# First stage of a transformer block: projections from x cast without the norm's factor, the factor applied where PSUM is evicted

## The chip, the cores and the metric

The kernel runs on one Trainium2 chip, on its 8 cores, cores 0 to 3 on one die and 4 to 7 on the other. Each core has TensorE (PE), VectorE (DVE), ScalarE (ACT), GpSimd (POOL) and SyncE (SP, which issues most DMAs). Engines run on their own and meet at semaphores. The metric is the device time of the slowest core in microseconds; it is given as the median of several runs.

## The reference

One block of a network over 2048 tokens of 1024 channels: a mixer (stick-breaking attention, a gated linear recurrence and a gated spatial mix, side by side), a cross-attention to 256 memory tokens, and a convolutional gated feed-forward layer, each between norms. What the first stage computes is this, cut:

```python
def rmsnorm(x, g):                       # _rms: x * rsqrt(mean(x*x) + EPS)
    return _rms(x) * g
h = rmsnorm(x, norm_mix_pre)
q, k, v, xr, yg, su, sv = split(h @ w_in)          # widths 512 512 512 256 256 256 256
b_out = rg_lru(causal_dwconv(xr, ...)) * gelu(yg)
c_out = spatial_gating(gelu(su), gelu(sv), sg_norm, sg_w, sg_b)   # u * (w @ rmsnorm(v) + b)
```

## The kernel before, in words

Each core owns 256 tokens (plus 2 for a later convolution: T = 258) and computes everything for them alone. Tokens lie along the free dimension, and D = 1024 channels are KD = 8 tiles of 128 partitions. Earlier tokens come in 8 chunks of 256, nearest first; chunk 0 is the core's own. Every product of float32 matrices is made from high and low parts of both factors (fp32r, `hi` and the rest `lo`), three matmuls each (`products`, lines 167 to 169 of the profile): high by high, high by low, low by high.

The program is a row of stages, each in a `Place`, whose end is a barrier of all engines: a block that makes constants (`constants`: the identity, ones, and a DMA of all gain columns into `columns`), then `own_projections`, then `attention` (names that begin with `sb_`), then the rest.

In a stage each engine has a program written out by hand and runs it in order; there is no planner. `own_projections` projects the core's window of WIN = 384 tokens. SP loads the window `xT` in 8 slices into `own_x`, then 20 weight tiles of 512 KB: 10 "units" used once (`w_own`: four for q, four for yg and su, two halves for sv) and 10 "resident" tiles (`w_res`: for k, xr and v), which stay for all chunks, each unit alternating with a resident one. `Weights` runs a tile through: a raw slot, its high part by ScalarE (`hi`, L140), its low part by DVE (`lo`, L147), a wait of PE for both, and three slots of high and low parts for units.

Before the first product stands the norm: ScalarE squares the slices (L190), DVE adds pairs (L187), PE averages them by a matmul with ones (L612), ScalarE takes the root (L207), DVE inverts (L213), DVE and POOL multiply x by the factor (L234), ScalarE casts the product times the gain (L257) to `hi`, and DVE takes the rest (L262) as `lo`, tile `all_h`. `PARTS` are then the products with resident weights: four key tiles, two convolution inputs, two value tiles. The queries' parts are written to both halves of the partitions, by ScalarE (L490, L491) and DVE (L568).

Chunk 1 is loaded in this stage (`N1`, a `ChunkNorm`), squared (ScalarE), added (POOL), averaged (PE), inverted and multiplied by DVE (L348). Its cast into `hi` and `lo` (L984, L1079) is the first work of `attention`, where PE's first product waits for it. A chunk's first products there are a value tile of 24 matmuls, 512 columns wide, then the first scores (L1191).

Of the kernel before, what the change touches and what calls it, by code (L numbers as in the profile page):

```python
# [14 lines left out]
F32 = mybir.dt.float32  # L15
# [6 lines left out]
P = 128  # L22
# [86 lines left out]
class Weights:  # L109
# [6 lines left out]
    def __init__(self, nc, S, raw, whi, wlo):  # L116
        self.nc, self.RAW, self.SLOTS, self.raw, self.whi, self.wlo = nc, len(raw), len(whi), raw, whi, wlo
        self.raw_in = [S.sem(f"w_raw_in{s}") for s in range(self.RAW)]
        self.hi_ready, self.ready, self.used = S.sem("w_hi_ready"), S.sem("w_ready"), S.sem("w_used")
        self.to, self.unit_at, self.cast, self.rest, self.taken = [], [], 0, 0, 0  # L120
# [21 lines left out]
    def lo(self, dve, upto):  # L142
        while self.rest < min(upto, len(self.to)):
            u = self.rest
            (n, hi, lo, *free), self.rest = self.to[u], u + 1
            dve.wait_ge(self.hi_ready, u + 1)
            self.nc.vector.tensor_tensor(lo, self.raw[u % self.RAW][:, 0:n], f32(hi), ALU.subtract).then_inc(self.ready, 1)  # L147
# [119 lines left out]
def constants(nc, ctx, A):  # L267

    sb = lambda n, s, dt=F32: ctx.enter_context(nc.sbuf_tensor(n, s, dt))
    C = {"ident": sb("ident", [P, P]), "ones": sb("ones", [P, P]), "cols": sb("columns", [P, COLS]),  # L270
         "eps": sb("eps", [P, 1]), "halo_valid": sb("halo_in", [P, HALO])}
    made, in_place = nc.alloc_semaphore("const_made"), nc.alloc_semaphore("const_in")
    with nc.Block() as block:
        @block.sync
        def _(sp):
            sp.dma_start(C["cols"][:, :], A["cols"]).then_inc(in_place, 16)
            sp.dma_start(C["halo_valid"][:, :], A["halo_valid"][0].partition_broadcast(P)).then_inc(in_place, 16)
            sp.wait_ge(in_place, 32)

        @block.gpsimd  # L280
        def _(pool):
            nc.gpsimd.memset(C["ident"][:, :], 0.0).then_inc(made, 1)
            nc.gpsimd.memset(C["ones"][:, :], 1.0)
            nc.gpsimd.memset(C["eps"][:, :], EPS)
            pool.wait_ge(made, 1)
            nc.gpsimd.affine_select(out=C["ident"][:, :], in_=C["ident"][:, :], pattern=[[-1, P]],
                                    compare_op=ALU.not_equal, fill=1.0, base=0, channel_multiplier=1).then_inc(made, 1)
            pool.wait_ge(made, 2)
    return C
# [86 lines left out]
def own_projections(nc, PS, C, A, B, yg_d, sg_d):  # L376


    with Place(nc, "own") as S:
        x = S.sb("x", [P, KD, WIN])  # L380


        flat, n, RAW, SLOTS = x[:, :, :].rearrange("p k t -> p (k t)"), KD * P, 2, 3
        raw = S.sb("w_raw", [P, RAW, n])
        whi, wlo = S.sb("w_hi", [P, SLOTS, n], F32R), S.sb("w_lo", [P, SLOTS, n], F32R)
        W = Weights(nc, S, [raw[:, s] for s in range(RAW)] + B["early"] + [flat[:, s * n:(s + 1) * n] for s in range(2)],
                    [whi[:, s] for s in range(SLOTS)], [wlo[:, s] for s in range(SLOTS)])
        out = flat[:, 2 * n:2 * n + LT * T].rearrange("p (s t) -> p s t", t=T)
        VT = WIN // P
        su, mixed = S.sb("su", [P, LT, T]), S.sb("mixed", [P, LT, T])  # L390
        sv, gB = raw[:, 0, 0:VT * SG].rearrange("p (t c) -> p t c", c=SG), raw[:, 0, VT * SG:(VT + 1) * SG]
        wT = raw[:, 1, 0:SGG * P].rearrange("p (g t) -> p g t", t=P)
        bB, svq = flat[:, 0:LT * T].rearrange("p (m t) -> p m t", t=T), flat[:, LT * T:LT * T + SG]
        squares = flat[:, n:n + LT * T].rearrange("p (m t) -> p m t", t=T)
        NG = Norm(nc, S, C, "ng", [PS[:, 6]], T, squares, flat[:, n + LT * T:n + (LT + 1) * T].rearrange("p (o t) -> p o t", o=1),
                  ((0, LT),))
        ss, rt = S.sb("ss", [P, VT]), S.sb("rt", [P, VT])
        sg_in, sv_copied, sv_squared, sv_rooted, sv_inv, sv_normed, w_set = (S.sem(t) for t in (
            "sg_in", "sv_copied", "sv_squared", "sv_rooted", "sv_inv", "sv_normed", "w_set"))
        sg_mixed, biased, done, sg_scaled, sg_out = (S.sem(t) for t in ("sg_mixed", "biased", "done", "sg_scaled", "sg_out"))  # L400
        hi, lo = B["h"][:, 0], B["h"][:, 1]
        e, u1, d, eq, ln, pos = (S.sb(t, [P, LT]) for t in ("e", "u1", "den", "eq", "ln", "pos"))
        step, expd, lnd = S.sem("step"), S.sem("expd"), S.sem("lnd")

        added, SQ = S.sem("added"), 4
        squares = B["x"][:, :, :].rearrange("p k t -> p (k t)")[:, 0:SQ * WIN].rearrange("p (s t) -> p s t", t=WIN)
        N = Norm(nc, S, C, "n", [PS[:, 7]], WIN, squares, S.sb("R", [P, 1, WIN]), by_pairs=True)
        H = Normed(nc, S, C, "h", N, x, x, "mix_pre", hi, lo)
        N1 = ChunkNorm(nc, S, C, B)
# [1731 lines left out]
```

## Time and profile before

| | |
|---|---|
| median of 3 runs (lowest, highest) | 906.79 us (905.96, 930.87) |
| the profiled execution | 906.78 us |
| its span on the slowest core (core 5) | 905.0 us |
| spans of the 8 cores | 895.0 to 905.0 us |
| granted clock, by core | 0.932 to 0.961 |
| PE busy | 798.3 us, 88% of the span |
| DVE, ACT, POOL busy | 591.2, 491.0, 309.3 us |

The profile is of core 5. Its times begin with the first instruction of the span. Busy time of PE counts the time in which any matmul runs, so a slower clock shows as more busy time for the same matmuls; the granted clock is a share of 2.4 GHz. `[idle before <-releaser]` behind an instruction is the time for which its engine stood still ahead of it and the instruction that ended it.

### The profile page before, as it was taken

The page shows a single profiled execution, that of the slowest core. Times are in us where ns is not written, and L with a number is a line of the kernel's source. Part 1 is how long each engine was busy: PE and PEld are TensorE (multiplying, and loading weights), DVE is VectorE, ACT ScalarE, POOL GpSimd, SP SyncE. Part 2 cuts the span into 40 slices and gives each one's busy share as a digit, 9 for nine tenths or more (in the row PEclk, how much of TensorE's full clock was granted, in tenths as well). Part 3 has the DMA queues.
Part 4 walks back from the last instruction along what each step waited for, and adds up shares of the span by engine and source line. Part 5 has one row for each costly group of instructions (what it writes and reads, how often), then busy time and mean ns, then how long its engine had stood idle before and what let it go on. Part 6 is the DMA issues. An engine that isn't in the chain of part 4 may idle for free. (4 is left out here: it accounts for less than half of the span.)

```text
span 905.0 us, 18003 instructions; the slowest of 8 cores (895.0 to 905.0 us)
## 1 busy us (share of the span) xinstructions
PE 798.3 (88%) x5676; PEld 745.6 (82%) x5676; DVE 591.2 (65%) x973; ACT 491.0 (54%) x908; POOL 309.3 (34%) x384
## 2 busy tenths in 40 slices
PE   2796969999999999999887797979889899998993
PEld 0696859888988888898777687978789899998993
DVE  3874346778878788787767738576656555566444
ACT  4673146474757566675666735455445556665430
POOL 0111025363636353544532200010203788882002
PEclk9988889999999999999988899999998899999997
DMA  6681020102010100001121226423142455554631
GB/s 191 182 226 30 1 82 1 48 1 66 7 47 2 48 2 24 26 1 48 71 71 70 89 87 207 158 69 118 48 162 94 141 169 184 185 190 156 202 106 46
DMA packets 32537, 82.73 MB, mean 91 GB/s; under 512 B 3504, under 2 KB 16560, under 8 KB 32448
## 3 DMA queue, kind: packets, MB, share of 16 engines
q1 hardware_dynamic: 32256, 81.07, 28.3%
q8 instruction: 49, 0.80, 0.4%
q0 software_dynamic: 192, 0.53, 0.2%
q14 instruction: 40, 0.33, 0.1%
HBM read 79.49 MB, written 2.11 MB: 90 GB/s over the span
## 5 line engine op out<-in xcount | busy, mean ns | idle before, releaser
L140 ACT ACTIVATE all_res_whi<-all_res_raw 128x1024 fp32r<-128x1024 f32 (+1 forms) x100 | 110.4, 1108 | 87.5 <-PE PS L169 75.5
L167 PE MATMUL PS<-blk_h_hi,all_res_whi 128*128 128x258 f32 x480 | 143.9, 300 | 14.6 <-DVE blk_h_lo L1350 8.6
L168 PE MATMUL PS<-blk_h_lo,all_res_whi 128*128 128x258 f32 x480 | 141.2, 294 | 0.0
L169 PE MATMUL PS<-blk_h_hi,all_res_wlo 128*128 128x258 f32 x480 | 141.0, 294 | 0.0
L167 PEld LDWEIGHTS PS<-blk_h_hi,all_res_whi 128*128 128x128 f32 x480 | 97.3, 203 | 17.2 <-issue 17.1
L1090 DVE TENSOR_TENSOR_SCAN sb_stick<-sb_leave,sb_start 128x514 f32<-128x514 f32 (+1 forms) x71 | 93.0, 1310 | 22.0 <-ACT sb_leave L997 17.1
L154 POOL TENSOR_TENSOR all_res_wlo<-all_res_raw,all_res_whi 128x1024 fp32r<-128x1024 f32 x40 | 95.9, 2397 | 28.4 <-ACT all_res_whi L140 25.0
L168 PEld LDWEIGHTS PS<-blk_h_lo,all_res_whi 128*128 128x128 f32 x480 | 97.9, 204 | 0.2
L169 PEld LDWEIGHTS PS<-blk_h_hi,all_res_wlo 128*128 128x128 f32 x480 | 97.5, 203 | 0.0
L902 POOL COPY sb_left<-sb_stick 128x2 f32<-128x2 f32 (+1 forms) x71 | 17.6, 248 | 213.8 <-DVE sb_stick L1090 213.8
L167 PE MATMUL PS<-all_h_h,all_res_kw_hi 128*128 128x256 f32 x256 | 75.6, 295 | 1.2 <-ACT sb_u L948 1.2
L147 DVE TENSOR_TENSOR all_res_wlo<-all_res_raw,all_res_whi 128x1024 fp32r<-128x1024 f32 x44 | 55.8, 1274 | 30.1 <-ACT all_res_whi L140 29.9
L169 PE MATMUL PS<-all_h_h,all_res_kw_lo 128*128 128x256 f32 x256 | 73.2, 286 | 0.0
L168 PE MATMUL PS<-all_h_h,all_res_kw_hi 128*128 128x256 f32 x256 | 73.1, 286 | 0.0
L906 POOL TENSOR_TENSOR sb_take<-sb_stick 128x512 f32<-128x512 f32 (+1 forms) x71 | 70.8, 997 | 0.2 <-issue 0.2
L167 PE MATMUL PS<-all_res_vw_hi,all_h_h 128*128 128x512 f32 x128 | 51.7, 404 | 9.5 <-DVE all_h_h L1079 6.8
L167 PE MATMUL PS<-tail_big_ah,all_res_whi 128*128 128x256 f32 x176 | 51.0, 290 | 3.0 <-DVE all_res_wlo L154 2.1
L167 PEld LDWEIGHTS PS<-all_h_h,all_res_kw_hi 128*128 128x128 f32 x256 | 49.8, 195 | 2.2 <-issue 1.9
L168 PE MATMUL PS<-all_res_vw_lo,all_h_h 128*128 128x512 f32 x128 | 51.3, 400 | 0.0
L169 PE MATMUL PS<-all_res_vw_hi,all_h_h 128*128 128x512 f32 x128 | 51.1, 399 | 0.0
L168 PEld LDWEIGHTS PS<-all_h_h,all_res_kw_hi 128*128 128x128 f32 x256 | 49.8, 194 | 0.3
L169 PEld LDWEIGHTS PS<-all_h_h,all_res_kw_lo 128*128 128x128 f32 x256 | 49.7, 194 | 0.0
(332 smaller groups left out, 2473.3 us busy)
## 6 DMA issues: line engine op xcount, KB each, us to landing
all_res_raw<-w_up SPq DMA_DIRECT2D x44, 512.0 KB, 3.3
all_res_raw<-w_down SPq DMA_DIRECT2D x16, 704.0 KB, 4.9
all_res_raw<-w_kv SPq DMA_DIRECT2D x16, 512.0 KB, 4.5
all_x_x<-xT SPq DMA_DIRECT2D x7, 1024.0 KB, 6.1
all_res_raw<-w_out SPq DMA_DIRECT2D x8, 512.0 KB, 4.5
all_res_raw<-w_q SPq DMA_DIRECT2D x8, 512.0 KB, 3.2
all_res_raw<-w_o SPq DMA_DIRECT2D x8, 512.0 KB, 3.8
own_x<-xT SPq DMA_DIRECT2D x8, 192.0 KB, 6.1
```

The costliest lines, as they stand in the source:

```text
L140: self.nc.scalar.activation(hi, self.raw[u % self.RAW][:, 0:n], ACT.Copy).then_inc(self.hi_ready, 1)
L147: self.nc.vector.tensor_tensor(lo, self.raw[u % self.RAW][:, 0:n], f32(hi), ALU.subtract).then_inc(self.ready, 1)
L154: ops.tensor_tensor(lo, self.raw[u % self.RAW][:, 0:n], f32(hi), ALU.subtract).then_inc(self.ready, 1)
L167: nc.tensor.matmul(out, wh, xh, start=start, stop=False)
L168: nc.tensor.matmul(out, wh, xl, start=False, stop=False)
L169: return nc.tensor.matmul(out, wl, xh, start=False, stop=stop)
L902: nc.gpsimd.tensor_copy(left[0:n, slots[g][1], 0:q].unsqueeze(2), stick[0:n, g % 2, 0:q, 0:1])\
L906: nc.gpsimd.tensor_tensor(take[0:n, g % 2, 0:q], stick[0:n, g % 2, 0:q, 1:], stick[0:n, g % 2, 0:q, 0:CH], ALU.subtract).then_inc(weighed, 1)
L1090: nc.vector.tensor_tensor_scan(flat(stick[:, g % 2]), flat(leave[:, g % 2]), flat(start), 1.0, ALU.mult, ALU.add)\
```

## The change

The block of constants is gone: the columns' DMA is the first of `own_projections` on SP, and POOL makes identity, ones and EPS there. The window comes from an input of its own, `x_own`, laid out by partition, in four DMAs (`window`), two of the first weights between them. The order of units is now yg and su, the two halves for sv, then q; resident tiles have loads, slots and semaphores of their own (`R_`), issued by SP after the units.

`hi` and `lo` are cast from x times the gain (`cast`, `rest`), without the norm's factor. The squares are taken after them; DVE adds them up (`fold`), PE averages them in the middle of the first half for sv, and the factor R follows. It enters when a product leaves PSUM: DVE multiplies PSUM by R in place for units and keys (`scale`, `key`), and on the way out for the convolution inputs (`conv`). Where tokens lie on partitions (sv and values), the factor is needed as a column: PE turns R by three small matmuls (`turn`), DVE copies the result to `Rt`, and ScalarE and DVE scale by it. PE interleaves the first two units by k-step. Queries are written to one half of the partitions each, and four DMAs issued by POOL copy the other halves. Chunk 1 is cast at the end of this stage, its second half scaled by POOL, and `attention` waits for no cast of chunk 1. The store of the gated part is waited for in the last stage (`sg_out`). PSUM banks are dealt out anew.

```diff
-    with nc.Block() as block:
-        @block.sync
-        def _(sp):
-            sp.dma_start(C["cols"][:, :], A["cols"]).then_inc(in_place, 16)
...
-            sp.wait_ge(in_place, 32)
...
+                sp.dma_start(C["cols"][:, :], A["cols"]).then_inc(cols_in, 16)
+                window(0)
+                W.load(sp, A["w_own"][0])
+                W.load(sp, A["w_own"][1])
+                for j in range(1, KD // 2):
+                    window(j)
+                for u in range(2, UNITS):
+                    W.load(sp, A["w_own"][u])
+                resident(0)
+                resident(1)
+                sp.wait_ge(h_lo, KD)
+                sp.wait_ge(squared, KD)
...
+                sp.wait_ge(averaged, 1)
+                N1.load(sp, A, 1, 0)
...
+                N1.add(pool, 0, 0)
+                N1.add(pool, 1, 0)
+                pool.wait_ge(q_rest, QUERY)
+                for t in (B["qh"], B["ql"]):
+                    both = t[:, :, :].rearrange("p (m s) t -> p m s t", s=2)
+                    pool.dma_start(both[HD:P, :, 0], both[0:HD, :, 0]).then_inc(q_out, 16)
+                    pool.dma_start(both[0:HD, :, 1], both[HD:P, :, 1]).then_inc(q_out, 16)
+                N1.scale(pool, nc.gpsimd, 1, 0)
...
+                def cast(k):
+                    act.wait_ge(x_in[k // 2], 16)
+                    nc.scalar.activation(hi[:, k], x[:, k], ACT.Copy, scale=column(C, "mix_pre", k)).then_inc(h_hi, 1)
...
+                W.hi(act, 7)
+                act.wait_ge(made, 2)
+                act.wait_ge(averaged, 1)
+                nc.scalar.activation(R[:, :], PS[:, 7, 0:WIN], ACT.Sqrt, bias=C["eps"][:, :], scale=1.0 / D).then_inc(rooted, 1)
+                W.hi(act, 8)
+                for i in range(GELU):
+                    gelu(i)
...
+                value(0)
+                act.wait_ge(projected, PAIRS + LT + 1)
+                for k in range(KD):
+                    act.wait_ge(N1.scaled[k // (KD // 2)], 1)
+                    nc.scalar.activation(hi[:, k, 0:CH], B["x"][:, k], ACT.Copy, scale=column(C, "mix_pre", k)).then_inc(n1_hi, 1)
+                value(1)
...
+                def scale(i):
+                    dve.wait_ge(W.used, order(i) + 1)
+                    nc.vector.tensor_tensor(unit_out(i), unit_out(i), R[:, WIN - T:], ALU.mult).then_inc(unit_scaled, 1)
...
+                def key(m):
+                    dve.wait_ge(projected, m + 1)
+                    nc.vector.tensor_tensor(part_out(m), part_out(m), R[:, WIN - CH:], ALU.mult).then_inc(part_scaled, 1)
+                    dve.wait_ge(part_hi, m + 1)
+                    rest_keys(nc, B, m, part_out(m)).then_inc(part_lo, 1)
...
+                nc.vector.reciprocal(R[:, :], R[:, :]).then_inc(inverted, 1)
+                dve.wait_ge(inverted, 1)
+                scale(0)
+                dve.wait_ge(turned, 1)
+                nc.vector.tensor_copy(Rt[:, :], PS[:, 7, WIN:WIN + VT]).then_inc(rt_set, 1)
+                for i in range(1, GELU):
+                    scale(i)
+                W.lo(dve, 8)
+                W.lo(dve, 9)
+                for m in range(QUERY):
+                    scale(GELU + m)
+                    query(m)
+                    if m == 0:
+                        W.lo(dve, UNITS)
+                    R_.lo(dve, m + 1)
+                key(0)
+                R_.lo(dve, 5)
...
+                for i in range(2, GELU):
+                    unit(i)
+                gate_values(0)
+                gate_values(1)
+                turn()
+                pe.wait_ge(rt_set, 1)
+                unit(GELU)
+                for m in range(1, QUERY):
+                    pe.wait_ge(copied, m)
+                    unit(GELU + m)
+                pe.wait_ge(copied, GELU)
+                part(0)
...
+                pe.wait_ge(sv_normed, VT)
+                pe.wait_ge(w_set, 1)
+                pe.wait_ge(q_rest, QUERY)
+                for m in range(LT):
+                    gating(m)
...
-                        pe.wait_ge(h_lo, KD * (chunk - 1) + k + 1)
+                        if chunk > 1:
+                            pe.wait_ge(h_lo, KD * (chunk - 2) + k + 1)
```

The order in which the instructions stand shows it at three places. First DVE, from the last of the small operations at the program's start (`all_neg`), before:

```order
L556 TENSOR_SCALAR all_neg<-own_den 128x2
L187 TENSOR_TENSOR all_x_x<-all_x_x 128x384 x4
L147 TENSOR_TENSOR own_w_lo<-own_w_raw,own_w_hi 128x1024 x2
L213 RECIPROCAL own_R<-own_R 128x384
L234 TENSOR_TENSOR own_x<-own_x,own_R 128x384 x3
L262 SCALAR_TENSOR_TENSOR all_h_h<-own_x,columns,all_h_h 128x384
L234 TENSOR_TENSOR own_x<-own_x,own_R 128x384
```

and now:

```order
L647 TENSOR_SCALAR all_neg<-own_den 128x2
L592 SCALAR_TENSOR_TENSOR all_h_h<-own_x,columns,all_h_h 128x384 x2
L147 TENSOR_TENSOR own_w_lo<-own_w_raw,own_w_hi 128x1024 x2
L592 SCALAR_TENSOR_TENSOR all_h_h<-own_x,columns,all_h_h 128x384 x6
L147 TENSOR_TENSOR own_w_lo<-all_mix_early_kk,own_w_hi 128x1024
L598 TENSOR_TENSOR all_x_x<-all_x_x 128x768
L600 TENSOR_TENSOR all_x_x<-all_x_x 128x384
```

The reciprocal of the norm and the multiplies by it stood ahead of the parts of x (`all_h_h`); now the parts of x and the first weights' low parts come first, and the sums of squares behind them.

Second DVE again, from the last unit's low part to the first key (`kk`), before:

```order
L147 TENSOR_TENSOR own_w_lo<-att_vs_raw,own_w_hi 128x1024
L147 TENSOR_TENSOR all_res_xw_lo<-own_x,all_res_xw_hi 128x1024 x2
L147 TENSOR_TENSOR all_res_vw_lo<-own_w_raw,all_res_vw_hi 128x1024 x2
L147 TENSOR_TENSOR all_res_vw_lo<-all_mix_early_kk,all_res_vw_hi 128x1024 x2
L372 TENSOR_TENSOR all_mix_kk<-PS,all_mix_kk 64x256
L373 TENSOR_TENSOR all_mix_kk<-PS,all_mix_kk 64x256
```

and the same place now, from the last query (`att_ql`):

```order
L604 TENSOR_TENSOR PS<-PS,own_R 128x258
L610 TENSOR_TENSOR att_ql<-PS,att_qh 64x258 x2
L147 TENSOR_TENSOR all_res_kw_lo<-own_x,all_res_kw_hi 128x1024
L615 TENSOR_TENSOR PS<-PS,own_R 128x256
L354 TENSOR_TENSOR all_mix_kk<-PS,all_mix_kk 64x256
L355 TENSOR_TENSOR all_mix_kk<-PS,all_mix_kk 64x256
L147 TENSOR_TENSOR all_res_xw_lo<-att_vs_raw,all_res_xw_hi 128x1024
```

The low parts of resident weights stood in a row ahead of the keys; now one stands behind each query and each key, and each of these begins with a multiply in PSUM (`PS<-PS,own_R`).

Third ScalarE, from the end of the first stage into the attention stage (names `sb_`; a branch is where a block begins or ends), before:

```order
L207 ACTIVATE own_x<-PS,eps 128x258
L517 ACTIVATE att_vs_vs<-PS 128x8x64
L432 UNCONDITIONAL_BRANCH
L924 UNCONDITIONAL_BRANCH
L926 ACTIVATE sb_ident_r<-ident 128x128
L984 ACTIVATE all_h_h<-all_x_x,columns 128x256 x8
L987 ACTIVATE sb_bar_r<-sb_take 128x768
L997 ACTIVATE sb_leave<-PS 128x2x256
```

and now:

```order
L578 ACTIVATE all_h_h<-all_x_x,columns 128x256 x8
L511 ACTIVATE att_vs_vs<-PS,own_Rt 128x8x64
L421 UNCONDITIONAL_BRANCH
L1074 UNCONDITIONAL_BRANCH
L1076 ACTIVATE sb_ident_r<-ident 128x128
L1136 ACTIVATE sb_bar_r<-sb_take 128x768
L1146 ACTIVATE sb_leave<-PS 128x2x256
```

The eight casts of chunk 1 (`all_h_h<-all_x_x`) moved from behind the stage's end to ahead of it, in front of the last value's high part.

## Rows read from the trace of the kernel before

**Rows 1.** Stretches: us; then busy us (records) of PE, PEld, DVE, ACT, POOL; PEclk; DMA.
```profile
5.53:29.06 23.53, 5.80 (x9) 2.28 (x9) 13.79 (x25) 11.61 (x18) 3.89 (x3) 1.00 0.78 226
29.06:35.06 6.00, 5.98 (x25) 5.44 (x26) 4.49 (x9) 3.81 (x6) 0.00 (x0) 1.00 0.19 75
35.06:41.10 6.04, 6.04 (x51) 6.04 (x51) 5.18 (x9) 5.17 (x10) 0.00 (x0) 1.00 0.77 220
41.10:62.50 21.40, 21.40 (x162) 21.37 (x162) 18.94 (x23) 17.87 (x26) 1.25 (x2) 0.81 0.97 261
62.50:75.80 13.30, 13.30 (x108) 12.99 (x107) 5.43 (x6) 8.17 (x18) 4.94 (x4) 0.99 0.28 86
79.83:86.40 6.57, 6.57 (x31) 6.57 (x32) 0.73 (x2) 0.00 (x0) 0.00 (x0) 0.50 0.00 0
123.90:127.60 3.70, 3.70 (x17) 3.05 (x16) 0.00 (x0) 0.00 (x0) 0.00 (x0) 0.99 0.10 18
```

**Rows 2.** Timeline around the barrier: start us, us, engine, line, operation, [idle before <-releaser].
```profile
114.35 0.69 DVE L579 TENSOR_TENSOR att_vs_vs<-PS,att_vs_vs 128x512 fp32r<-128x512 f32 x1 [1.07 <-ACT att_vs_vs L517]
114.96 1.22 DVE L348 TENSOR_TENSOR all_x_x<-all_x_x,att_R 128x1024 f32<-128x1024 f32 x1
117.59 1.28 ACT L926 ACT_TABLE_LOAD   x1 [3.35 <-PEq L91]
119.11 3.29 ACT L984 ACTIVATE all_h_h<-all_x_x,columns 128x256 fp32r<-128x256 f32 x8
119.71 3.36 DVE L1079 SCALAR_TENSOR_TENSOR all_h_h<-all_x_x,columns,all_h_h 128x256 fp32r<-128x256 f32 x8 [3.53 <-ACT all_h_h L984]
120.34 0.77 PE L167 MATMUL PS<-all_res_vw_hi,all_h_h 128*128 128x512 f32 x1 [6.78 <-DVE all_h_h L1079]
127.61 0.28 PE L1191 MATMUL PS<-all_mix_kk,att_qh 128*128 128x256 f32 x1
```

**Rows 3.** Timeline of SP, DVE and ACT before the first projection.
```profile
1.06 0.39 SPq L276 DMA_DIRECT2D columns<-cols  x1
5.57 0.16 DVE L542 SCALAR_TENSOR_TENSOR all_neg<-columns 128x2 f32<-128x2 f32 x1 [5.57 <-PEq L273]
10.26 0.16 DVE L556 TENSOR_SCALAR all_neg<-own_den 128x2 f32<-128x2 f32 x1
19.91 1.28 ACT L207 ACT_TABLE_LOAD   x1
21.89 2.55 DVE L213 RECIPROCAL own_R<-own_R 128x384 f32<-128x384 f32 x1 [0.67 <-ACT own_R L207]
```

**Rows 4.** Waits of PE, 66 to 118 us: us in total, times, longest.
```profile
PE PS L647 <- DVE own_w_raw L589: 4.0, 1, 4.0
```

**Rows 5.** DMA issues up to 120 us: count, KB each, median us to landing.
```profile
own_w_raw<-w_own SPq DMA_DIRECT2D x3, 512.0 KB, 9.1
sb_take<-bar SPq DMA_DIRECT2D x1, 384.0 KB, 4.1
columns<-cols SPq DMA_DIRECT2D x1, 128.0 KB, 2.1
```

**Rows 6.** Tile own_x up to 36 us: ns minimum/median/maximum; first and last start.
```profile
L262 DVE SCALAR_TENSOR_TENSOR all_h_h<-own_x,columns,all_h_h x8: 605/605/1345, 27.6 to 32.9; 128x384 fp32r<-128x384 f32 x8
L234 DVE TENSOR_TENSOR own_x<-own_x,own_R x5: 545/558/1349, 24.5 to 29.8; 128x384 f32<-128x384 f32 x5
```

**Rows 7.** Groups by line up to 118 us: busy us, mean ns, idle before.
```profile
L568 DVE TENSOR_TENSOR att_ql<-PS,att_qh 64x258 fp32r<-64x258 f32 x16 | 6.8, 425 | 0.9 <-ACT att_qh L491 0.6
L147 DVE TENSOR_TENSOR own_w_lo<-own_w_raw,own_w_hi 128x1024 fp32r<-128x1024 f32 x3 | 3.7, 1224 | 1.2 <-ACT own_w_hi L140 1.2
L140 ACT ACTIVATE own_w_hi<-own_w_raw 128x1024 fp32r<-128x1024 f32 x3 | 3.2, 1055 | 0.9 <-DMA own_w_raw<-w_own 0.9
L490 ACT ACTIVATE att_qh<-PS 64x258 fp32r<-64x258 f32 x8 | 3.1, 383 | 1.4 <-PE PS L169 1.4
```

**Rows 8.** Groups of the whole page: busy us, mean ns of one.
```profile
L154 POOL TENSOR_TENSOR all_res_wlo<-all_res_raw,all_res_whi 128x1024 fp32r<-128x1024 f32 x40 | 95.9, 2397 | 28.4 <-ACT all_res_whi L140 25.0
```

More of the change, by code:

```diff
@@ L400, in own_projections @@
[L400 to L407, printed above, removed]
@@ L496, in _ @@
[L496 to L501 removed]
+                act.wait_ge(cols_in, 16)
+                cast(0)
+                cast(1)
+                W.hi(act, 2)
+                for k in range(2, KD):
+                    cast(k)
+                W.hi(act, 3)
+                for k in range(4):
+                    square(k)
@@ L504, in _ @@
+                query(3)
                 for t in range(VT):
@@ new lines, in _ @@
+                R_.hi(act, 7)
+                key(3)
+                R_.hi(act, 9)
+                for m in range(LT):
+                    act.wait_ge(done, m + 1)
+                    NG.square(mixed[:, m], m)
+                N1.root(act, PS[:, 5], 0)
+                R_.hi(act, 10)
+                NG.root(act)
+                value(0)
[3 more added lines that the diff above has]
+                    nc.scalar.activation(hi[:, k, 0:CH], B["x"][:, k], ACT.Copy, scale=column(C, "mix_pre", k)).then_inc(n1_hi, 1)
@@ new lines, in _ @@
+                R_.lo(dve, 7)
+                key(3)
+                R_.lo(dve, 8)
+                for m in range(LT):
+                    for half in range(2):
+                        rows = slice(half * SGD, (half + 1) * SGD)
+                        dve.wait_ge(sg_mixed, 2 * m + half + 1)
+                        nc.vector.tensor_tensor(mixed[rows, m], PS[rows, GATE_BANK[m][half], 0:T], bB[rows, m], ALU.add).then_inc(biased, 1)
+                    dve.wait_ge(biased, 2 * m + 2)
+                    nc.vector.tensor_tensor(mixed[:, m], mixed[:, m], su[:, m], ALU.mult).then_inc(done, 1)
@@ L637, in _, with average @@
                                             a == 0, a == KD - 1)
+                        if (half, t) == (0, 0):
+                            average()
                     last.then_inc(W.used, 1)
+                def average():
+                    pe.wait_ge(made, 2)
+                    pe.wait_ge(folded, 4)
+                    for s in range(2):
+                        last = nc.tensor.matmul(PS[:, 7, 0:WIN], C["ones"][:, :], sq[:, s], start=(s == 0), stop=(s == 1))
+                    last.then_inc(averaged, 1)
@@ L639, in gating, with turn @@
+                def turn():
+                    pe.wait_ge(inverted, 1)
+                    for t in range(VT):
+                        last = nc.tensor.matmul(PS[:, 7, WIN + t:WIN + t + 1], R[:, t * P:(t + 1) * P], C["ident"][:, 0:1],
+                                                start=True, stop=True)
+                    last.then_inc(turned, 1)
                 def gating(m):
-                    pe.wait_ge(sv_normed, VT)
-                    pe.wait_ge(w_set, 1)
-                    if m:
-                        pe.wait_ge(biased, 2 * m)
@@ new lines, in _ @@
+                first = W.unit(pe, P)
+                for k in range(2):
+                    pe.wait_ge(h_lo, k + 1)
+                    unit_step(0, first, k)
+                second = W.unit(pe, P)
+                for k in range(2):
+                    unit_step(1, second, k)
+                for k in range(2, KD):
+                    pe.wait_ge(h_lo, k + 1)
+                    one = unit_step(0, first, k)
+                    two = unit_step(1, second, k)
+                one.then_inc(W.used, 1)
```

477 lines of the change are left out of this document (243 added, 234 removed).

## Prediction

> **What bounds the kernel now.** I read the stretches of the span first [rows 1]. TensorE (PE) has a first-stage stretch from 29.06 to 113.6 us, then a gap, then the attention stage, which begins on all engines at 117.59 after a barrier of all engines (ScalarE's first instruction there; its first cast is at 119.11) [rows 2]. Since every core works alone and the stages are separated by such barriers, a microsecond off the first stage is a microsecond off the end, as long as the attention stage starts as it does now. Four things in the first stage cost time. PE does no projection before 29.06: it waits for the window of x to be squared, averaged, inverted, multiplied and split, which the chain of VectorE (DVE) rows shows step by step [rows 3]. It stands still for 4.0 us later [rows 4]. After that, and at its start, it runs at half pace: 31 matmuls in 6.57 us at granted clock 0.50 (1.2 of the 2.4 GHz), against 51 in 6.04 us at 1.00 [rows 1]. In the first 6.00 us of projections the pace is half too (25 in 6.00), though the clock column says 1.00 there; I go by the pace. And from 41.1 to 62.5 the granted clock is 0.81 (162 in 21.40 us). So one matmul of some 256 columns takes 0.118, 0.132 or 0.212 us by clock. At the attention stage's start PE waits for the chunk's two halves of h and begins at 120.34, 2.75 us after the barrier; its first scores come at 127.61 [rows 2].
>
> The profiled execution took 906.78 us, 1.78 more than its span of 905.0, and the median of the runs is 906.79, so I sum against 906.8. Within 2%, or 18 us, no change can be told surely for this kernel.
>
> **The change part by part.** I follow a new first stage in its own times.
>
> *Start.* Without the block of constants, the table of gain columns is issued at 1.06 us as now [rows 3] and lands 2.1 us later [rows 5], so DVE begins at 3.2 instead of 5.57. Its small serial operations last 10.42 - 5.57 = 4.85 us [rows 3], until 8.05. Then two low parts of x (0.605 each [rows 6]) and the first weight's low part (1.23 [rows 7]): the first matmul is at 10.5. The second unit's low part ends at 11.7, the third k-step's at 12.3; from there two units advance together, 6 matmuls or 1.3 us at half pace per k-step against 0.6 on DVE and on ScalarE, so PE sets the pace. What may undo this are the loads: 0.13 + 0.39 + 2 x 0.52 = 1.57 MB lie before the second weight, 7.0 us at the 226 GB/s of the present start [rows 1], so until 10 us; its cast and low part follow (1.06 + 1.23) until 12.3. That is 0.6 us more for the second unit only. I keep 12.3.
>
> *First units.* With some 10 of 48 matmuls done at 12.3, and half pace for 6.0 us more as between 29.06 and 35.06 (28 matmuls), ten remain at 0.118: 19.6 us. The next units' parts are ready then: three buffers stand ready for four units, and casts and low parts (1.06, 1.23) are shorter than a unit (24 x 0.118 = 2.8).
>
> *Two more units, two half units of gate values, the average.* 48 + 72 matmuls at 0.132 are 15.8 us, plus about 1.5 for the two matmuls of the average (four such, all of PE's work before 29.06, took 5.80 at half pace [rows 1]), less 0.3 for the first ones still at 0.118: 36.6. I take the clock of 0.81 since the stretch that had it, units under full load of all engines, is this one. The norm's factor is ready earlier: averaged at 28.6, then table load and square root on ScalarE (21.89 - 19.91 = 1.98) and a reciprocal of 2.55 [rows 3]: 33.2. Here the chain that now stands before PE is hidden under the gate values, with 3.4 us to spare. Turning the factor onto partitions and copying it, which the trace does not show, I bound by 0.3 and 1.2 us from its three small matmuls and one small DVE copy with three handovers; I take 0.7, the middle: 37.3.
>
> *Queries, and the resident weights.* PE needs 96 x 0.132 = 12.7 us for four queries: 50.0. But DVE now has between 37.3 and the keys: three multiplications of PSUM by the factor (not in the trace; the nearest rows are the low parts of queries from PSUM, 0.425, and of values, 512 wide, 0.69 [rows 2, 7]; width counts, so I take 0.43), two weights' low parts, then four times [multiply 0.43, wait for ScalarE's two copies 0.77 and two handovers of 0.1, two query low parts 0.85, a resident low part 1.23] = 3.5, and one more weight: 1.3 + 2.5 + 0.6 (waiting for a cast) + 14.0 + 1.2 = 19.6, until 56.9. The query copies that DMAs of POOL now make remove 8 operations on each of the two engines (16 x 0.425 becomes 8); the four DMAs are issued after POOL's additions, near 68, and need to land only by the stage's end. DVE's new wait for the turned factor holds up two weights' low parts; the first, at 39.9, is still ahead of the query that needs it (40.5). SP's waits for the first resident low parts hold up the gate's constants until about 52, which are needed near 66. The first key tile's last k-steps need the fourth resident part, so the tile ends at 57.7 and not at 52.8. This is where the gain is not complete: DVE sets the pace, PE pauses for 4.9 us in two pieces.
>
> *Keys, gate, convolution inputs.* On DVE: four keys of 0.43 + 0.97 + 0.85 = 2.25, four resident low parts (4.9), the gate values' normalisation (three of 0.43, a reciprocal and a clear, 1.75), about 2.0 waiting at the second key because ScalarE first does a square root with its table load, a square of chunk 1 and a cast (about 1.3, 0.3, 1.05 and 1.06 there, by the table load and squares of the same kind), 1.0 for POOL's additions beside it: 57.7 + 18.6 = 76.3; six gate operations (0.43) and the small norm's squares and average (1.0): 79.9. PE alone would need 8.6 + 3.0 + 5.9 + 0.9 = 18.4, until 76.1, so it has 3.8 us of slack here, which can pay for a half-clock stretch after the pause above. The two value tiles follow: 48 matmuls of 0.22 (17 in 3.70 us, the last stretch of [rows 1]) are 10.6, until 90.5.
>
> *Stage end, where chunk 1's cast now stands.* After 78.9, DVE does two resident low parts, one convolution input, a reciprocal (1.7) until 83.5; the first half of chunk 1's scaling (1.22 [rows 2]) can wait for the other half on POOL. In the trace DVE's 0.55 multiply took up to 1.35 while POOL multiplied [rows 6]; POOL's half here (128x1024) is 2.40 [rows 8], so I take 1.5 between 0 and 2.4. Then another convolution input, reciprocal (1.76), two small multiplies, a value's low part (0.69): 90.0. The eight low parts of chunk 1 (3.36 [rows 2]; ScalarE's eight casts, 3.29, run ahead) and the last value's (0.69) end at 94.0; they lie beside the last value tile on PE. To the barrier's end it takes 1.4 as from 116.18 to 117.59: 95.4. The Trainium skill's page "SBUF — State Buffer", section "SBUF: two separate sides", in my words: the port pair that VectorE and GpSimd share is held for a whole instruction, and the loser stands still. By that the wait is the full 2.4, and the sum 0.9 more; the 1.35 of [rows 6], one multiply behind another, agrees with it.
>
> *Attention stage.* 117.59 - 95.4 = 22.2 us earlier, and PE's 2.75 us wait at its start goes, since the parts of h are there: 24.9. Next in line there is the mask's load, 4.1 us [rows 5] and a copy of 0.83, 5 us together, covered by the 7.3 us from PE's first matmul to its first scores. Those 7.3 are for 24 value matmuls, which at 0.22 would take 5.3; the half pace in them I keep, since PE stands still about 3 us before. So 906.8 - 24.9 = 881.9: **882 us**.
>
> On the clock: the row shows 0.81 from 41.1 to 62.5 and 0.99 for the equally dense stretch after it. The Trainium skill's page "TensorE: Matmul & The Clock Gate", section "Part 1: The HAM clock gate", says of a peak-current limiter that with three cores of a die in dense matmuls it takes the die to 13/16 and holds it while the load lasts. The trace agrees with the level, not with the holding. By the rule the parts and values would also run at 0.132 for 0.118: some 3 us on PE, of which the slack above takes the part before the values and 1.2 remain, 883.
>
> **The rivals.** (a) PE, not DVE, sets the pace: the waits of DVE for ScalarE overlap better than I add them. Then from 50.0 PE needs 11.5 + 18.4 - 8.6 + 10.6 = 31.9, and 2.7 to the barrier's end: 84.6, so 33.0 + 2.75 less: 871. For it: in the present stage DVE's busy share is 18.94 of 21.40 with no PE wait. Against it: there no DVE operation waited for PSUM to be multiplied first. (b) The clock stays at half after the pauses in the first key tile: the remaining 72 + 48 matmuls at 0.212, 48 value matmuls at twice 0.22, gating 5 and two averages 2 are 53.6 from 57.7, stage end 114: 3.6 + 2.75 less, 900. For it: the present half-clock stretch followed a pause of 4.0; against it: it ended after 6.57 us while PE worked on. (c) Slower: PE is fed in such small pieces from the start that it never leaves half pace. 254 unit matmuls from 12.3 at 0.212 and the average end at 68, then come 58.7 us of keys (the 53.6 and 24 x 0.212) and 2.7: 129.4, 11.8 later and 2.75 back: 916. It costs 0.094 per matmul, so it decides from 24.9 / 0.094 = 265 of the stage's 456 matmuls on. Against it, the k-steps of two units leave PE no wait after 12.3. (d) The casts do not start early, since loads come late: with the 9.1 us that a weight needs to land now [rows 5], the second at 11.5 and its low part at 15, about 3 later: 885, within my forecast's range.
>
> **How the numbers follow.** My sum, with (d), has 0.64; (a) 0.18; (b) 0.13; (c) 0.05. Own bounds of the sum: down 0.7 (turn) + 2.5 (POOL, both) + 2 (full pace at the attention stage's start) + 2 (units at full clock) + 4 (handovers), to 871; up 3.5 (PSUM multiplies at 0.69), 3 (loads), 1.2 (clock), 1 (port), 2 (pauses at half clock beyond the slack), to 893. That covers (a), so the range is 870 to 894 and leaves (b) and (c) out, 0.18. Faster by over 2%, below 888.7: (a), and 0.64 but for a tail of 0.04, 0.78, and a little of (b): 0.80; within 2%: 0.15; slower: 0.05, for a (c) with longer waits.
>
> **What would show it.** In the profile after: the first projection near 10.5 and no wait for the norm; the multiply by the factor in PSUM near 0.43; PE idle for about 5 us in the first key tile with DVE's resident low part as releaser; the last value tile ending near 90, the attention stage beginning near 95 and its first matmul at once. It is wrong if PE waits for loads before 20 us, if DVE is not the releaser of PE's waits, if half-clock stretches fill the parts, or if the attention stage takes the time back.

## The result, and the profile after

The changed kernel took 883.95 us (median of 4 runs, 882.75 to 885.18), beside 907.75 for the kernel before (4 runs, 905.96 to 930.87): the ratio is 0.9744, with a 95% interval of 0.9715 to 0.9773. The forecast was 882. In some executions of any of these kernels the cores of one die show a lower granted clock and run longer (the 930.87 is one); such runs are left out of every ratio here. The profiled execution took 882.75 us with a span of 881.0 on core 1, so 24.0 us less span, where the sum had 24.9.

The stretches of the first stage come first, with the columns of [rows 1]; the last is from the attention stage's first matmul to its first scores.

```profile
4.18:11.77 7.59, 0.01 (x1) 0.04 (x1) 4.41 (x17) 5.00 (x8) 0.00 (x0) 1.00 1.01 280
11.77:16.00 4.23, 4.23 (x22) 4.23 (x23) 4.23 (x7) 3.75 (x7) 0.00 (x0) 1.00 1.06 330
16.00:36.00 20.00, 19.49 (x159) 18.89 (x158) 12.47 (x14) 12.42 (x18) 0.00 (x0) 1.00 0.82 267
36.00:49.00 13.00, 12.99 (x108) 12.99 (x108) 9.65 (x15) 8.10 (x14) 0.00 (x0) 1.00 0.36 121
49.00:53.00 4.00, 1.14 (x8) 0.77 (x6) 2.65 (x5) 3.44 (x8) 0.00 (x0) 0.99 0.74 205
53.00:59.60 6.60, 4.47 (x21) 4.50 (x22) 3.67 (x7) 4.43 (x11) 0.00 (x0) 0.50 0.98 158
59.60:70.00 10.40, 9.13 (x77) 8.95 (x77) 7.30 (x13) 5.52 (x9) 6.82 (x8) 0.99 0.65 196
70.00:73.30 3.30, 3.30 (x18) 3.30 (x17) 2.08 (x4) 1.38 (x4) 0.00 (x0) 0.50 1.20 210
73.30:91.20 17.90, 17.62 (x97) 15.16 (x96) 17.19 (x24) 8.37 (x17) 3.18 (x1) 1.00 0.05 16
94.38:101.33 6.95, 6.95 (x24) 5.62 (x25) 0.00 (x0) 2.40 (x3) 3.00 (x7) 0.79 0.25 68
```

TensorE (PE) projects from 11.77 in place of 29.06 and is dense from 16 to 49, all of it at clock 1.00: the stretch at 0.81 of [rows 1] is not there. Then come a pause, 6.6 us at 0.50 (1.2 of 2.4 GHz), a shorter stretch at 0.50 from 70.0 to 73.3, and a dense end in which VectorE (DVE) is busy 17.19 of 17.90 us.

The waits of PE up to 96 us, in total, times and longest, answer to [rows 4]: two pieces, 5.0 us together, in the first key tile, released by DVE's resident low parts.

```profile
PE PS L167 <- DVE own_w_lo L147: 11.8, 1, 11.8
PE PS L167 <- DVE all_res_kw_lo L147: 5.0, 2, 2.6
PE PS L167 <- PEq L91: 3.5, 1, 3.5
PE PS L756 <- DVE own_w_wT L685: 1.3, 1, 1.3
PE PS L167 <- DVE own_Rt L663: 0.5, 1, 0.5
```

The timeline around the start, the factor and the barrier answers to [rows 2, 3].

```profile
4.18 0.16 DVE L633 SCALAR_TENSOR_TENSOR all_neg<-columns 128x2 f32<-128x2 f32 x1 [4.18 <-DMA columns<-cols]
8.88 0.16 DVE L647 TENSOR_SCALAR all_neg<-own_den 128x2 f32<-128x2 f32 x1
11.77 0.55 PE L167 MATMUL PS<-all_h_h,own_w_hi 128*128 128x258 f32 x1 [11.77 <-DVE own_w_lo L147]
29.92 2.55 DVE L659 RECIPROCAL own_R<-own_R 128x384 f32<-128x384 f32 x1 [2.28 <-ACT own_R L533]
36.01 0.36 PE L167 MATMUL PS<-all_h_h,own_w_hi 128*128 128x258 f32 x1 [0.52 <-DVE own_Rt L663]
81.54 3.18 POOL L330 TENSOR_TENSOR all_x_x<-all_x_x,att_R 128x1024 f32<-128x1024 f32 x1 [12.27 <-DVE att_R L325]
82.39 3.42 DVE L330 TENSOR_TENSOR all_x_x<-all_x_x,att_R 128x1024 f32<-128x1024 f32 x1
89.27 3.25 DVE L710 SCALAR_TENSOR_TENSOR all_h_h<-all_x_x,columns,all_h_h 128x256 fp32r<-128x256 f32 x8
92.43 0.74 DVE L626 SCALAR_TENSOR_TENSOR att_vs_vs<-PS,own_Rt,att_vs_vs 128x512 fp32r<-128x512 f32 x1
94.34 1.28 ACT L1076 ACT_TABLE_LOAD   x1 [2.63 <-PEq L91]
94.38 0.76 PE L167 MATMUL PS<-all_res_vw_hi,all_h_h 128*128 128x512 f32 x1 [3.46 <-PEq L91]
101.33 0.28 PE L1340 MATMUL PS<-all_mix_kk,att_qh 128*128 128x256 f32 x1
```

The attention stage opens at 94.34 in place of 117.59, and PE starts at once. The issues answer to [rows 5], the groups of evictions to [rows 7].

```profile
own_w_raw<-w_own SPq DMA_DIRECT2D x6, 512.0 KB, 7.0
sb_take<-bar SPq DMA_DIRECT2D x1, 384.0 KB, 3.0
columns<-cols SPq DMA_DIRECT2D x1, 128.0 KB, 3.0
```

```profile
L610 DVE TENSOR_TENSOR att_ql<-PS,att_qh 64x258 fp32r<-64x258 f32 x8 | 3.4, 424 | 3.9 <-ACT att_qh L502 3.9
L604 DVE TENSOR_TENSOR PS<-PS,own_R 128x258 f32<-128x258 f32 x8 | 3.3, 431 | 0.3 <-DVE own_R L659 0.2
```

For what follows I read two marks on all eight cores and take the median: the barrier (ScalarE's first instruction of attention) and the first scan of attention on DVE. The time is that of the slowest core, and cores of one execution differ by far more behind the first stage (spans of 872.0 to 881.0) than at the barrier (94.2 to 96.2).

| kernel | barrier, median (range) | first scan |
|---|---|---|
| before; a second profile of it | 115.7 (112.2 to 117.6); 117.5 (114.0 to 119.7) | 128.0; 130.0 |
| changed; a second profile of it | 95.7 (94.2 to 96.2); 94.9 (93.8 to 96.0) | 104.9; 104.3 |
| first four low parts on GpSimd | 90.7 (90.0 to 91.7) | 100.1 |
| chunk 1 scaled by DVE alone | 94.4 (93.8 to 96.1) | 103.7 |
| casts of chunk 1 back in attention | 93.9 (93.4 to 95.1) | 106.0 |
| casts wait for the factor | 109.2 (108.3 to 109.9) | 118.2 |
| eight low parts on GpSimd, order changed | 90.7 (90.1 to 91.6) | 99.5 |
| before, units first | 117.7 (115.9 to 119.7) | 129.2 |

So the barrier comes 21.3 us earlier (means of the two medians, 116.6 and 95.3) and the first scan 24.3; from first to last, the attention stage's scans take the same on both kernels (392.1 to 392.8 in the two profiles of each, medians over the cores).

### The profile page after: what moved, and what is told of

Read it like the earlier page. It is cut to its first block and busy times, and to the rows that moved or that the text cites. A ratio compares the mean times of both kernels' runs of the same rounds, so it can differ in the third digit from the quotient of the medians.

```text
span 881.0 us, 17933 instructions; the slowest of 8 cores (872.0 to 881.0 us)
## 1 busy us (share of the span) xinstructions
PE 786.0 (89%) x5678; PEld 738.8 (84%) x5678; DVE 591.4 (67%) x974; ACT 487.7 (55%) x898; POOL 308.5 (35%) x382
## 5 line engine op out<-in xcount | busy, mean ns | idle before, releaser
L167 PEld LDWEIGHTS PS<-blk_h_hi,all_res_whi 128*128 128x128 f32 x480 | 95.2, 198 | 16.2 <-issue 16.0
L154 POOL TENSOR_TENSOR all_res_wlo<-all_res_raw,all_res_whi 128x1024 fp32r<-128x1024 f32 x40 | 96.1, 2403 | 25.6 <-ACT all_res_whi L140 22.3
L168 PEld LDWEIGHTS PS<-blk_h_lo,all_res_whi 128*128 128x128 f32 x480 | 95.9, 200 | 0.2
L169 PEld LDWEIGHTS PS<-blk_h_hi,all_res_wlo 128*128 128x128 f32 x480 | 95.4, 199 | 0.0
L1381 PE MATMUL PS<-ident,sb_take 128*128 128x128 f32 (+1 forms) x270 | 40.9, 272 | 11.1 <-POOL sb_take L1056 11.1
```

The source lines that it names most:

```text
L154: ops.tensor_tensor(lo, self.raw[u % self.RAW][:, 0:n], f32(hi), ALU.subtract).then_inc(self.ready, 1)
L167: nc.tensor.matmul(out, wh, xh, start=start, stop=False)
L168: nc.tensor.matmul(out, wh, xl, start=False, stop=False)
L169: return nc.tensor.matmul(out, wl, xh, start=False, stop=stop)
L1381: last = nc.tensor.transpose(bank[:, k, r * P:r * P + n], take[0:n, g % 2, r, k * P:(k + 1) * P], C["ident"][0:n, 0:n])
```

## Experiments

**The changed kernel again**, as the reference for the three that ran beside it.

> The changed kernel once more, beside the three that follow, so that they are compared with it on one chip. Every theory expects the ratio to the kernel before that it had, 0.9744 within its interval of 0.9715 to 0.9773, and the first stage's barrier at 94.3 us in its profile.

Ratio 0.9766 (0.9741 to 0.9792), inside the expected interval; barrier 94.9 for 94.3.

**Four low parts on GpSimd.** Is it DVE's chain that stops PE in the first key tile, and does that cost time?

```
  @block.gpsimd
+     R_.lo(pool, 4, nc.gpsimd)        # DVE's R_.lo(dve, m + 1) then has none left
      N1.add(pool, 0, 0)
```

> The changed kernel with the low parts of the first four resident units on GpSimd, which does nothing from 20 to 60 us; VectorE loses four operations of 1.23 us among the query evictions. My theory (VectorE's chain paces the queries, and TensorE's pause of 5.0 us in the first key tile and the half clock behind it from 53 to 60 us are its doing): the pause goes, the first key eviction moves from 56.9 to about 52 us, the granted clock stays at 1.00 there, the barrier comes 3 to 5.5 us earlier, time about 879.5. First rival (the delay is absorbed later, where VectorE waits for ScalarE and for loads anyway): the barrier stays within 1 us of 94.3, time 884. Second rival (GpSimd's 2.4 us an operation is itself too slow or stops VectorE): the pause stays at 3 us or more, time 884 or above.

Ratio 0.9710 (0.9665 to 0.9755), barrier 90.7, 4.3 us before its reference and inside the 3 to 5.5 expected. The interval of the ratio overlaps that of the reference, so the time alone doesn't show the gain. Waits of PE and three stretches of it (core 1):

```profile
PE PS L757 <- DVE own_w_wT L686: 2.8, 1, 2.8
PE PS L167 <- POOL all_res_kw_lo L147: 0.8, 1, 0.8
```

```profile
49.00:53.00 4.00, 3.21 (x27) 3.03 (x26) 1.28 (x3) 3.74 (x12) 1.51 (x1) 1.00 0.93 99
60.00:63.00 3.00, 0.24 (x3) 0.04 (x1) 2.86 (x5) 0.00 (x0) 2.86 (x4) 1.00 0.62 238
63.00:69.60 6.60, 6.54 (x30) 6.57 (x31) 4.17 (x8) 4.28 (x7) 1.31 (x3) 0.50 0.87 161
```

The pause of 5.0 is 0.8, and the clock stays at 1.00 from 49 to 63; so the chain of DVE did set the pace, and rival (a) falls. But a new pause appears at 60, before the gate, and the half clock follows it there. GpSimd cost DVE's query evictions nothing:

```profile
42.90 2.49 POOL L147 TENSOR_TENSOR all_res_kw_lo<-att_vs_raw,all_res_kw_hi 128x1024 fp32r<-128x1024 f32 x1 [1.13 <-ACT all_res_kw_hi L140]
43.17 0.43 DVE L605 TENSOR_TENSOR PS<-PS,own_R 128x258 f32<-128x258 f32 x1
44.58 0.86 DVE L611 TENSOR_TENSOR att_ql<-PS,att_qh 64x258 fp32r<-64x258 f32 x2 [0.97 <-ACT att_qh L503]
```

**Both halves of chunk 1's scaling on DVE.**

```
- N1.scale(pool, nc.gpsimd, 1, 0)
  N1.scale(dve, nc.vector, 0, 0)
+ N1.scale(dve, nc.vector, 1, 0)
```

> The changed kernel with both halves of the scaling of chunk 1 on VectorE. My theory (the half on VectorE took 3.42 us in place of 1.22 because GpSimd's half ran beside it): two operations of 1.22 us, 2.44 in place of 3.42, and the barrier at 93.3, 1.0 us earlier; time 883. Rival (the shape itself is slow when other engines are busy): two operations of 2.4 us or more each, barrier 1.4 us later or worse, time 885.5.

```profile
82.88 2.35 DVE L330 TENSOR_TENSOR all_x_x<-all_x_x,att_R 128x1024 f32<-128x1024 f32 x2
```

Two operations in 2.35, where one took 3.42 beside GpSimd: the price of the neighbour is shown, the rival falls. From the gate's first addition to its last operation of the stage, DVE takes 16.83 us in place of 17.89 on six of the eight cores: the expected microsecond is there. On the other two (18.88) DVE waits 1.5 for ScalarE's last copy, which waits for PE's last value tile. So at the barrier little of it is left (94.4, with 93.3 expected and 94.9 in the reference), and the ratio of 0.9769 (0.9724 to 0.9814) can't show it.

**Casts of chunk 1 back in attention**, with attention's own code of the kernel before.

```
  value(0)                                  # first stage, ScalarE and DVE
- for k in range(KD): ... n1_hi / n1_lo ... # eight casts, eight low parts
  value(1)
- if s == 0 and 0 < it < NC:                # attention, ScalarE and DVE
+ if s == 0 and it < NC:
```

> The changed kernel with the casts of chunk 1 put back to the start of attention, as in the kernel before; all else stays. My theory: VectorE's 3.25 us leave the stage's end, but TensorE's last tile ends at 91.2 and its eviction takes 0.7 and 0.74, so the barrier comes only 1.0 to 1.4 us earlier (93.0 to 93.3); behind it TensorE waits 2.75 us again; together 1.3 to 1.8 us slower than the changed kernel, 885.5. Rival (the move is hidden, since attention's first scores wait for something else, the bar or ScalarE): 883, faster by the 1.2. Other rival (the barrier does not move): slower by the whole 2.75, 886.7.

Barrier 93.9, 1.1 earlier; PE's first matmul of attention 2.75 behind it again (93.72 and 96.47 on core 1); first scan 106.0, 1.7 later. Ratio 0.9789 (0.9752 to 0.9825), about 2 us above the reference, too little for the time to tell, but of the expected size at both marks. At the first scan the move of the casts is worth 1.1 to 1.7 us, by the two profiles of the changed kernel (104.9 and 104.3).

**The casts wait for the factor.**

```
  @block.scalar                         @block.vector
+ squares 0 to 7, W.hi(act, 2)        + fold(0); fold(1); W.lo(dve, 2)
  root                                  reciprocal of R
+ act.wait_ge(inverted, 1)            + rest(0) .. rest(7); W.lo(dve, 3) .. (7)
+ cast(0) .. cast(7)                    scale(0) ...
  @block.tensor: average() stands first
```

> The changed kernel, in which the first casts of the rows wait for the norm's factor again, though they do not use it: squares, their sum over the partitions, root and reciprocal come first, and everything else (no constants block, one order of loads, scaling at eviction, chunk 1 cast in the stage) stays. My theory (not waiting for the factor is the larger part of the early start, the missing constants block and the new order of loads the rest): rows land by 13 us, sum at 16.5, root behind a table load at 18.3, reciprocal at 20.9, first matmul at 21.6 in place of 11.7 (29.06 in the kernel before), first two units done at 27.5 in place of 19.0, about 8 us later through the stage, barrier near 102, time 892. Rival (the factor is nearly the whole of the gain): 14 us later or more, time 898 or above. Other rival (VectorE or the loads pace the stage behind it, and take the delay up): barrier within 3 us of 94.3, time 887 or below.

Its runs took 905.39 (profiled), 903.31, 948.72 and 962.82 us; the last two are left out as above. The first two come near the kernel before beside them (906.64 to 915.29), but a time is that of one slowest core, here at a mean clock of 0.93. The median core's span was 891.8 and 892.8 us, against 875.2 to 877.4 in the four runs of the changed kernel and 897.1 to 907.4 for the kernel before: some 16 us of the gain are gone there, not all of it. On core 1:

```profile
18.19 2.90 PE L735 MATMUL PS<-all_x_x,ones 128*128 128x384 f32 x4 [18.19 <-DVE all_x_x L598]
21.17 1.28 ACT L525 ACT_TABLE_LOAD   x1 [2.96 <-PE PS L735]
23.15 2.55 DVE L650 RECIPROCAL own_R<-own_R 128x384 f32<-128x384 f32 x1 [2.83 <-ACT own_R L525]
27.34 0.55 PE L167 MATMUL PS<-all_h_h,own_w_hi 128*128 128x258 f32 x1 [6.25 <-DVE all_h_h L590]
```

The first projection is at 27.34 and the barrier at 109.2, 13.9 behind the changed kernel's 95.3: my 8 was too small. The sum over the partitions was done at 21.1 and not at 16.5, the first projection came 5.7 later than expected, and the barrier 5.9 later than 8 would give; the first rival's 14 is met but for 0.1. So of the 21.3 us at the barrier, 13.9 are that the casts no longer wait, with the rest of the change in place. (The edit also sets the squares and the average ahead of the casts, and the splits of three weights behind them; it measures all of that order.) The rest of the change, taken together, is 7.4: 1.7 before the first projection (28.9 us before, 27.1 here, medians over the cores) and 5.7 behind it. No run divides these further, but for the casts of chunk 1.

**Where did the clock of 0.81 go?** The profile after has none of it in the first stage, with PE as dense. Two kernels add work beside the dense matmuls; what they add is read by nobody.

```
  @block.gpsimd                                   # first kernel
+ for i in range(10):                             # waits: two units used; before i = 4, Rt set
+     pool.dma_start(junk, A["w_own"][i]).then_inc(junk_in, 16)
+     pool.wait_ge(junk_in, 16 * (i + 1))
  @block.scalar, @block.vector                    # second kernel, besides
+ fill(act, "act", ...); fill(dve, "dve", ...)    # 6 copies, 12 subtractions
```

> The changed kernel plus ten loads of 0.5 MB into a tile that nobody reads, one after the other, from 19 and from 36 us on, so that the transfers beside the dense matmuls come near the share of 0.96 that they had at the granted clock of 0.81 in the kernel before. Theory A (the transfers beside dense matmuls took the clock to 0.81): a stretch at 0.81 comes back between 20 and 50 us. Theory B (VectorE and ScalarE at 88 and 83 percent beside TensorE did): the clock stays at 1.00 there. Theory C (neither of the two): 1.00 too. The later loads may make TensorE wait a few us.

> As the one before, and also six copies of 1.05 us on ScalarE and twelve subtractions of half that size on VectorE that nobody reads, put where these engines wait between 20 and 45 us. Theory A: 0.81 comes back, as with the loads alone. Theory B: 0.81 comes back here and not with the loads alone. Theory C: the clock stays at 1.00 in both.

From 16 to 36 us, the first (core 2) and the second (core 7):

```profile
16.00:36.00 20.00, 19.70 (x158) 19.09 (x157) 12.41 (x14) 12.72 (x18) 1.83 (x3) 1.00 0.94 272
```

```profile
16.00:36.00 20.00, 19.84 (x159) 19.14 (x158) 17.86 (x22) 16.45 (x23) 1.82 (x3) 1.00 0.86 255
```

The clock stays at 1.00 on all eight cores of both, the first with DMA at 0.94, the second with DVE at 89 and ScalarE at 82 percent, about as they were at 0.81 in [rows 1]; theories A and B do not hold for this stretch. (DMA is at 0.86 in the second, so neither has all three at once quite as high.) Further on, behind a pause of 3.0 us ahead of the queries, the second kernel shows 0.50, but not 0.81. (Both took 901 us: GpSimd's chain of loads kept its later work waiting, so that on core 2 of the first its sums began at 87 us; that time says nothing on the clock.) So the kernel before itself was profiled again.

> The kernel before, unchanged, profiled a second time: is the granted clock of 0.81 from 41 to 62 us its own, or that of one execution? If it belongs to the kernel's order and load, a stretch of some 15 to 20 us at 0.81 shows again on every core. If it was chance, the clock stays at 1.00 or dips elsewhere.

```
- ORDER = [("u", 0..5)] + [("r", k), ("u", k + 6), ...]
+ ORDER = [("u", k) for k in range(UNITS)] + [("r", k) for k in range(UNITS)]
```

> The kernel before, with the ten units of the own projections loaded and split first and the ten resident units behind them, in place of one after another in turn. Through the last six units of the own projections TensorE stays as dense as it was, with fewer loads and with about half of the copies on ScalarE and subtractions on VectorE beside it. Theory A and B together (0.81 came from the work beside the dense matmuls): the stretch at 0.81 goes or shrinks to under 10 us. Theory C (dense matmuls by themselves, at that time): 0.81 from about 41 us on, as before. Time: later residents make TensorE wait before the keys, some 5 to 15 us more.

The stretch of [rows 1] in the second profile of the kernel before, and with the units first (core 5 each):

```profile
41.10:62.50 21.40, 20.57 (x173) 20.40 (x172) 18.96 (x22) 18.13 (x26) 1.25 (x2) 1.00 0.95 230
```

```profile
41.10:62.50 21.40, 21.40 (x182) 21.40 (x182) 16.88 (x21) 17.44 (x25) 1.25 (x2) 1.00 0.90 223
```

The same program with the same load has 1.00 there on all eight cores, where the first profile had 0.81 to 0.87 on all eight. The 0.81 belonged to one execution. Since it did not come back, the kernel with the units first can't show what would remove it, and what made it stays open. Nor does a cost of it show at the barrier: with 173 matmuls for 162 in that stretch the barrier came no earlier (117.5, against 115.7; from the first projection on 89.1 us, against 87.2, medians over the cores). PE at full clock came earlier to waits that it does not set:

```profile
PE PS L647 <- DVE own_w_raw L589: 4.9, 1, 4.9
PE PS L647 <- DVE own_mixed L595: 2.9, 1, 2.9
PE PS L200 <- ACT own_x L190: 0.9, 1, 0.9
PE PS L167 <- DVE own_w_lo L147: 0.8, 1, 0.8
```

The first was 4.0 in [rows 4]; the last is new, PE overtaking DVE's low parts. (The second profile's run took 915.9 us and that with the units first 916.1, beside 906.44; one run of each tells no more.)

**More on GpSimd.** The version that the runs pointed to.

```
  @block.gpsimd: R_.lo(pool, 4, nc.gpsimd); query transfers; N1.add x2
+     for r in range(6, len(RESIDENTS)): R_.one(pool, nc.gpsimd, r)
  @block.vector: sv's normalisation behind R_.lo(dve, 5), ahead of key(1)
-     R_.lo(dve, 7) .. R_.lo(dve, 10);  N1.scale(.., 1, 0) from GpSimd to DVE
```

> A further version: the low parts of the first four and of the last four resident units on GpSimd, its transfers of the queries ahead of its sums, the gate's normalisation ahead of the second key eviction, both halves of the scaling on VectorE. With the first four alone on GpSimd, VectorE ran without a wait from 64 to 81 us, and TensorE paused for 2.8 us before the gate with a half clock from 63 to 70. My theory (VectorE's order is the bound from there to the stage's end): 4.9 us and 1.0 us less on VectorE, the pause and the half clock behind it gone, the barrier 4 to 5 us before the 89.6 of that version, near 85, time about 876. Rival (GpSimd beside VectorE costs as much as it saves, since operations that take 1.2 us alone take 2.4 and 3.4 beside it): barrier 88 to 90, time 880 to 882. Other rival (TensorE or ScalarE is the bound by then): barrier 87 to 88.

Ratio 0.9677 (0.9628 to 0.9727), barrier 90.7, as with four low parts alone: not the 85 of my theory, and nearest to the first rival's 88 to 90. Rows of its timeline on core 1; L696 is the gate's multiplication, 0.43 without a neighbour:

```profile
68.94 2.42 POOL L154 TENSOR_TENSOR all_res_vw_lo<-own_x,all_res_vw_hi 128x1024 fp32r<-128x1024 f32 x1 [0.20 <-POOL all_res_vw_lo L154]
69.37 2.28 DVE L696 TENSOR_TENSOR att_mixed<-att_mixed,own_su 128x258 f32<-128x258 f32 x1
72.66 1.54 DVE L696 TENSOR_TENSOR att_mixed<-att_mixed,own_su 128x258 f32<-128x258 f32 x1
77.17 3.72 DVE L330 TENSOR_TENSOR all_x_x<-all_x_x,att_R 128x1024 f32<-128x1024 f32 x2
```

and its longest wait of PE behind the start:

```profile
PE PS L200 <- ACT own_w_ngsq L190: 3.6, 2, 1.9
```

The 4.9 us taken off DVE came back as 1.85 + 1.11 + 1.37 = 4.3 in three places where both inputs lie in SBUF and GpSimd works beside; the pause went on, to the small norm (of the gated part, 3.6), and its half clock with it, 0.50 from about 75 to 79. At the stage's end DVE waits 1.1 to 1.5 us on every core for ScalarE's last copy, which waits for PE: here PE's last value tile ends the stage, so the two rivals both have a part, and no run separates them. Both versions reach the barrier 4 to 5 us before the changed kernel and are faster than the kernel before; their ratios (0.9710, 0.9677) lie below its 0.9744 and 0.9766, but the first interval overlaps both of its and the second one of them.

## Why the prediction was right, and where it was not

*Start: late by 1.3.* The first matmul came at 11.77, not 10.5. The table took 3.0 us to land where [rows 5] had 2.1 (2.0 to 3.2 over the cores of both profiles, 2.0 to 2.2 before), so DVE began at 4.18 and not at 3.2. A window and weights now stand behind it in the queue; that they are the cause is not shown. The small operations took 4.86 as taken; ScalarE then waited 0.51 and 0.83 for the first two weights, as in (d), but that put the second unit back by little.

*First units: 19.2 for 19.6.* Half pace lasted 3.6 us, until 15.35, not 6, and the second weight's low part ended at 12.9, not 12.3.

*Units, gate values, average at 0.81: the step that failed.* I took the clock of one profiled stretch for a property of the work under it. It was 1.00: units, gate values and average were done at 34.8, not 36.6, and the same stretch of the kernel before was at 1.00 when it was profiled again. The turn of the factor took 1.2 for my 0.7, the end of its bounds, so queries began at 36.01, not 37.3. The Trainium skill's page "TensorE: Matmul & The Clock Gate", section "Part 1: The HAM clock gate", has a limiter take a die to 13/16 for dense matmuls on three of its cores. All eight cores were dense from 16 to 49 us at 1.00, so the traces do not agree with it here.

*The chain behind the factor is hidden: right.* Reciprocal done at 32.5 (33.2 taken), with the gate values still running.

*DVE paces the queries: right.* The multiplication of PSUM took 0.431 (0.43 taken) and the cycle 3.55 (3.5). PE waited 5.0 in two pieces (4.9), with the releaser named. Moving four operations off DVE moved the barrier by 4.3.

*Half clock behind the pause.* I let the slack of 3.8 pay for it. The row at 53 shows it, and DVE waited 1.87 for PE in the first key; so the slack did not pay for all of it. As the key tile ended at 56.9 for 57.7 all the same, the value tiles began at 79.67, for 79.9 taken.

*Stage end: GpSimd's half was mis-sized.* 3.42 in place of 1.22 is 2.2 of standing still; I took 1.5, and the upper bound, GpSimd's whole operation of 2.4, was nearer. GpSimd's operation ended at 84.72, and 1.22 later is 85.94, where DVE's ended at 85.81: it did its work behind it. The Trainium skill's page "SBUF — State Buffer", section "SBUF: two separate sides", has the shared ports held for a whole instruction, and names among VectorE's operations that need them those "with two SBUF inputs". The trace agrees with both: the query evictions, with one input in PSUM, lost nothing beside GpSimd.

*Barrier 94.34 for 95.4; attention as taken.* PE's 2.75 went; the first scores followed 6.95 us behind the first matmul (7.3 taken). Earlier by 23.25 + 2.7 there, core 1 ended 24.0 earlier than core 5 had: cores differ by that much behind the first stage.

So the total of 882 for 883.95 rests on a right mechanism (not waiting for the factor, then DVE's chain) and on errors that largely cancel, which is luck. Against the sum, the profiled core stood 1.3 late at the first projection, 0.4 early after the first units, 1.3 early at the queries, 0.2 early at the value tiles and 1.1 early at the barrier; behind it 2.0 were lost. (b) and (c) did not come: the half clock ended after 6.6 and 3.3 us.

## What to carry to other kernels

A factor that multiplies whole columns can enter at eviction, and what that buys is the chain it no longer holds up, here 13.9 us; then look which engine got the evictions, since its chain was the next bound here. Profile the kernel before twice before a sum leans on a clock: the stretch at 0.81 was one execution's, and PE waited later anyway. In these runs work on GpSimd was free beside VectorE operations that read PSUM (0.43 with it and without), and cost 4.3 of the 4.9 us that it saved beside those with both inputs in SBUF.

## What had not been expected

The kernel before ran one stretch of 21 us at 0.81 to 0.87 on all eight cores in one execution and at 1.00 in another, under the same load (on core 5 DVE 18.94 and 18.96, ScalarE 17.87 and 18.13 of 21.40 us), and its first stage ended no earlier for it. Pauses of PE moved rather than went: 5.0 us in the first key tile, then 2.8 before the gate, then 3.6 before the small norm, each with some microseconds at 0.50 behind it. And GpSimd's own multiplication took 3.18 beside VectorE, where its subtraction of the same shape took 2.40 in [rows 8]. Its record opens at 81.54, while a low part of VectorE with two inputs in SBUF runs until 82.47; from there it is 2.25, so GpSimd seems to have stood still in its turn.
